# Scaling the softmax rows of query tiles 4 to 7 on two engines

**Profile.** One profiled execution on the slowest core, in us unless ns is written; L12 is line 12 of the kernel. 1 busy time (PEld: TensorE's weight loads), 2 busy tenths in 40 slices (PEclk: granted clock), 3 DMA queues, 4 the chain that ended last, 5 costly groups with the idle time before them and its releaser, 6 DMA issues. The chain is left out here.

```text
span 1309.3 us, 21542 instructions
## 1 busy us (share of the span) xinstructions
PE 1276.4 (97%) x8582; PEld 1239.5 (95%) x8582; DVE 707.1 (54%) x1386; ACT 441.8 (34%) x866; POOL 504.2 (39%) x543
## 2 busy tenths in 40 slices
PE   8999999999999999999999999899999999999997
PEld 8999999999999999989999999789999999998997
DVE  7457463456345443565334388456666666567145
ACT  7324232223222222343114332234443444336211
POOL 0344433525172426153665756412121222137422
PEclk9999999999999999999999999999999999999998
DMA  7231222222131211033423138912212211114412
GB/s 249 70 111 46 80 69 81 74 61 78 53 98 49 86 58 61 26 154 125 169 73 115 53 87 281 279 27 68 59 31 66 76 51 47 51 57 167 166 53 84
DMA packets 55507, 120.66 MB, mean 92 GB/s; under 512 B 12512, under 2 KB 30432, under 8 KB 55152
## 3 DMA queue, kind: packets, MB, share of 16 engines
q1 hardware_dynamic: 52400, 109.88, 25.6%
q0 software_dynamic: 2432, 8.78, 2.5%
q10 hardware_dynamic: 576, 0.63, 0.1%
HBM read 80.57 MB, written 35.89 MB: 89 GB/s over the span
## 5 line engine op out<-in xcount | busy, mean ns | idle before, releaser
L85 PE MATMUL psum<-act,fox_slot_hi 128*128 128x358 f32 (+1 forms) x552 | 183.4, 332 | 2.3 <-DVE act L1057 2.3
L86 PE MATMUL psum<-act,fox_slot_hi 128*128 128x358 f32 (+1 forms) x552 | 180.1, 326 | 0.0
L87 PE MATMUL psum<-act,fox_slot_lo 128*128 128x358 f32 (+1 forms) x552 | 180.0, 326 | 0.0
L1398 POOL TENSOR_SCALAR fox_rows<-fox_f_keys,fox_f_query 128x144 f32<-128x144 f32 (+3 forms) x64 | 51.4, 802 | 185.6 <-PE psum L723 182.4
L85 PEld LDWEIGHTS psum<-act,fox_slot_hi 128*128 128x128 f32 x552 | 104.2, 189 | 3.2 <-issue 3.0
L86 PEld LDWEIGHTS psum<-act,fox_slot_hi 128*128 128x128 f32 x552 | 104.2, 189 | 0.0
L87 PEld LDWEIGHTS psum<-act,fox_slot_lo 128*128 128x128 f32 x552 | 104.1, 189 | 0.0
L912 ACT ACTIVATE fox_rows<-fox_rows,fox_neg_max 128x144 f32<-128x144 f32 (+3 forms) x64 | 50.6, 791 | 103.2 <-DVE fox_neg_max L1147 102.3
L934 ACT ACTIVATE fox_pT_hi<-psum 128x512 fp32r<-128x512 f32 (+3 forms) x112 | 52.3, 504 | 92.9 <-PE psum L723 92.7
L85 PE MATMUL psum<-fox_slot_hi,act 128*128 128x256 f32 (+1 forms) x288 | 81.1, 282 | 0.0
L87 PE MATMUL psum<-fox_slot_hi,act 128*128 128x256 f32 (+1 forms) x288 | 81.0, 281 | 0.0
(11 more groups left out here) (417 smaller groups left out, 3937.2 us busy)
## 6 DMA issues: line engine op xcount, KB each, us to landing
out<-fox_key SPq DMA_DIRECT2D x8, 536.0 KB, 2.7
mix_resid<-in_xT SPq DMA_DIRECT2D x8, 536.0 KB, 3.9
resid_b<-mix_resid SPq DMA_DIRECT2D x8, 536.0 KB, 2.9
q_nope<-mla_nope SPq DMA_DIRECT2D x8, 536.0 KB, 4.9
mla_query<-q_nope SPq DMA_DIRECT2D x8, 536.0 KB, 3.9
mla_end_y<-resid_b SPq DMA_DIRECT2D x8, 536.0 KB, 5.9
fox_f_keys<-f_cum SPq DMA_DIRECT2D x8, 520.0 KB, 4.4
fox_stage<-in_fox_wg SPq DMA_DIRECT2D x8, 512.0 KB, 3.7
```

The source lines that it names most:

```text
L85: pe.matmul(out, lh, rh, start=start and k == 0, stop=False)
L86: pe.matmul(out, lh, rl, start=False, stop=False)
L87: last = pe.matmul(out, ll, rh, start=False, stop=stop and k == n - 1)
L1398: chain(pool.tensor_scalar(row[:, KEY_META:KEY_META + live], f_keys[h % 2][:, 0:live], 1.0, f_query[:, i + 1, h:h + 1], ALU.mult, ALU.add))
```

**Timings so far.**

- median of 3 runs: 1309.5 us (1309.05 to 1312.43)
- span of the profiled execution: 1309.3 us (the slowest and only core)
- mean granted TensorE clock: 0.993 of full speed
- TensorE busy: 1276.4 us, 97%
- VectorE busy: 707.1 us, 54%
- ScalarE busy: 441.8 us, 34%
- GpSimd busy: 504.2 us, 39%
- DMA: 120.66 MB, mean 92 GB/s

**Task.**

```python
def fox_core(q, k, v, fq, fk, mask):
    decay = jnp.swapaxes(fq, 1, 2)[:, :, :, None] - jnp.swapaxes(fk, 1, 2)[:, :, None, :]
    logits = jnp.einsum('bqhd,bkhd->bhqk', q, k).astype(jnp.float32) * (A_HEAD_DIM ** -0.5) + decay
    logits = jnp.where(mask, logits, NEG)
    p = jax.nn.softmax(logits, axis=-1).astype(v.dtype)
    return jnp.einsum('bhqk,bkhd->bqhd', p, v)

def mla_core(q_nope, q_rope, k_nope, k_rope, v, mask):
    logits = (jnp.einsum('bqhn,bkhn->bhqk', q_nope, k_nope)
              + jnp.einsum('bqhr,bkr->bhqk', q_rope, k_rope)).astype(jnp.float32) * MLA_SCALE
    ...
    p = jax.nn.softmax(logits, axis=-1).astype(v.dtype)
    return jnp.einsum('bhqk,bkhv->bqhv', p, v)
```

**Modification.** For tiles 4 to 7 of both layers, ScalarE scales the row up to column 512 (the first four key blocks) right after its exponential, once VectorE has taken the reciprocal; VectorE scales the columns from 512 on. TensorE waits for ScalarE's part before it transposes the first group, and for VectorE's part before the second and third. Tiles 0 to 3 stay as they were. The diff of the first layer; the second has the same edits, with `probs[n % 2]` in place of `rows[n % 3]`:

```diff
+WIDE_FROM, WIDE_CUT = 4, 4 * P
...
             def turn_probs(h, i, groups):
                 n = 8 * h + i
-                pe.wait_ge(probs_ready, n + 1)
                 if n == 0:
                     pe.wait_ge(zeroed, 1)
                 for g, blocks in list(enumerate(prob_groups(i)))[groups]:
+                    if i >= WIDE_FROM and g == 0:
+                        pe.wait_ge(first_scaled, (8 - WIDE_FROM) * h + i - WIDE_FROM + 1)
+                    else:
+                        pe.wait_ge(probs_ready, n + 1)
                     b = turn.bank((h, i, g))
...
+            def scale_first(h, i):
+                if i >= WIDE_FROM:
+                    n = 8 * h + i
+                    act.wait_ge(inv_done, n + 1)
+                    row = rows[n % 3][:, mla_pieces(i)[0]:WIDE_CUT]
+                    act.activation(row, row, ACT.Copy, scale=row_inv[:, n % 4:n % 4 + 1]).then_inc(first_scaled, 1)
...
                     if i < 7:
                         exp(h, i + 1)
+                        scale_first(h, i + 1)
...
-                row = rows[n % 3][:, first:first + used]
+                cut = WIDE_CUT if i >= WIDE_FROM else first
+                row = rows[n % 3][:, cut:first + used]
                 dve.tensor_scalar(row, row, row_inv[:, n % 4:n % 4 + 1], None, ALU.mult).then_inc(probs_ready, 1)
```

More of the change, by code:

```diff
@@ L336, in fox_layer @@
         turn_full, turn_rounded, turn_split = [sem("turn_full0"), sem("turn_full1")], sem("turn_rounded"), sem("turn_split")
-        scores_full, max_done, exp_done, inv_done, probs_ready = sem("scores_full"), sem("max_done"), sem("exp_done"), sem("inv_done"), sem("probs_ready")
+        scores_full, max_done, exp_done, inv_done, probs_ready, first_scaled = (
+            sem("scores_full"), sem("max_done"), sem("exp_done"), sem("inv_done"), sem("probs_ready"), sem("first_scaled"))
         decay_ready, f_loaded = sem("decay_ready"), [sem("f_loaded0"), sem("f_loaded1")]
@@ L1671, in latent_attention @@
         turn_rounded = sem("turn_rounded")
-        scores_full, max_done, exp_done, probs_ready, inv_done = sem("scores_full"), sem("max_done"), sem("exp_done"), sem("probs_ready"), sem("inv_done")
+        scores_full, max_done, exp_done, probs_ready, inv_done, first_scaled = (
+            sem("scores_full"), sem("max_done"), sem("exp_done"), sem("probs_ready"), sem("inv_done"), sem("first_scaled"))
         out_full, out_ready, out_stored = sem("out_full"), sem("out_ready"), [sem("out_stored0"), sem("out_stored1")]
@@ L2733, in exp, with scale_first @@
                                accum_out=row_sum[:, n % 4:n % 4 + 1]).then_inc(exp_done, 1)
+            def scale_first(h, i):
+                if i >= WIDE_FROM:
+                    n = 8 * h + i
+                    act.wait_ge(inv_done, n + 1)
+                    row = probs[n % 2][:, mla_pieces(i)[0]:WIDE_CUT]
+                    act.activation(row, row, ACT.Copy, scale=row_inv[:, n % 4:n % 4 + 1]).then_inc(first_scaled, 1)
             def turn_probs(h, i, groups):
@@ L2883, in rescale @@
                 dve.wait_ge(inv_done, n + 1)
-                row = probs[n % 2][:, first:first + used]
+                cut = WIDE_CUT if i >= WIDE_FROM else first
+                row = probs[n % 2][:, cut:first + used]
                 dve.tensor_scalar(row, row, row_inv[:, n % 4:n % 4 + 1], None, ALU.mult).then_inc(probs_ready, 1)
```

**Effect.** The kernel needs nearly the same time, 0.47% more.

| | before | after |
|---|---|---|
| median of 12 runs | 1311.69 us (1309.05 to 1313.44) | 1317.07 us (1313.91 to 1323.68) |
| ratio to before | | 1.0047 (95% interval 1.0031 to 1.0063) |
| span of the profiled execution | 1309.3 us | 1312.1 us |
| mean granted TensorE clock | 0.993 | 0.993 |
| VectorE busy | 707.1 us | 695.5 us |

The kernel is slower: by 0.47% in the ratio, with medians 5.4 us (0.41%) apart. Before had three runs when the prediction was made and has twelve here. The profiled execution of after is its shortest, at 1313.91 us, so its span lies nearer to that of before than the medians do. What the change did is therefore read from stretches of the two traces in which only the change differs: from the start of a layer's first transposition of scaled rows to the start of its last product with the values.

A forecast was written before the change was run, and what follows sets the result against it. The prediction took TensorE to set the end, so only its waits could shrink. Gains of 1.0 + 0.4 less a cost of 0.5 made about 1 us of 1309.5 us: 1308.5 us, between 1305.0 and 1311.5 us.

The forecast's parts named there:

- That TensorE sets the end: Attention of both layers: TensorE is busy almost without a break, with small softmax waits of 5.1 us and 0.9 us.
- VectorE's saved time is off its path: Both layers: a quicker scaling can win only in TensorE's waits; VectorE's busy time itself is off the path.
- The price of ScalarE's part, 0.62 us: Half of the tiles: ScalarE's scaling of about 400 columns, priced by its 400-column exponential at 0.62 us.
- the wait that was to stay in the other latent heads: Other latent heads: one wait of about 0.5 us stays, as ScalarE's rounding of transposed blocks stands behind its own scaling.
- I charge 0.5 us for the few places where the second is late: Latent tile 4: rounding moves to about 1007.0, first PSUM bank still free in time; 0.5 us charged for late second banks.
- The way to a slower kernel that the prediction named: Tile 4, all sixteen heads: 0.7 us delays reach TensorE with 0.4 us each, 6.4 us, 1316 us; slower by over 0.3%: 0.08.
- The gain of 0.4 us at the waits for scaled rows: Forgetting layer's transpositions: two waits for scaled rows total 0.9 us, of which half was given as gain, 0.4 in the sum.
- The gain of 1.0 us at the last latent tile: Last latent tile: scaling falls from 2.71 to about 1.65 us with 61% of columns; the 1.8 us wait behind it shrinks.

**Why the prediction was wrong.**

The prediction was 1308.5 us, within 1305.0 to 1311.5 us, as no measurable change. Measured were 1317.07 us and a ratio of 1.0047 (1.0031 to 1.0063).

The main cause of the loss is where the new instruction, ScalarE's scaling of up to 404 columns, stands in ScalarE's program order. It stands between the exponential of a tile and the rounding of what TensorE needs next, and it waits for VectorE's reciprocal. At three head starts of the forgetting layer the next head's first scores start 0.7 us later each, behind the low half of the query, and in the first head the transpositions of tile 5 start 0.6 us later behind a PSUM bank. With the same scaling moved behind these roundings in ScalarE's order, the work unchanged, the kernel took 1310.97 us, ratio 0.9994 (0.9976 to 1.0011), and the forgetting layer's stretch went from 509.61 to 506.58 us (505.42 us before the change). Of the 5.0 us that the two layers lost in the traces, this order accounts for 3.4 us.

Point by point:

- That TensorE sets the end, and that VectorE's saved time is off its path, was right: VectorE was busy 12 us less and the kernel did not get faster. The Trainium skill, page "Perfetto Trace Analysis", section "Optimizing Scalar/DVE Operations", says that offloading some work to ScalarE may make sense if VectorE is saturated. Here VectorE was busy for 54% of the span, and the measurement shows no gain in time.
- The price of ScalarE's part, 0.62 us, was right (0.631 us measured). So was the size of the wait that was to stay in the other latent heads, about 0.5 us (seven waits of 0.46 to 0.50 us), but not its reason: these waits stood there before the change too (0.46 to 0.47 us), when ScalarE scaled nothing.
- The step that failed was the cost: "I charge 0.5 us for the few places where the second is late". The prediction moved the rounding by 0.7 us at one place, tile 4 of a latent head, found that the first PSUM bank would still be free in time, and charged those 0.5 us for all the rest. At that place it held: the rounding came 0.64 us later, the low half 0.60 us, and the transpositions started on time. But it followed only the transposed blocks. Where a head ends in the forgetting layer, ScalarE also rounds the next head's query, behind the scaling, and at three of these places the reciprocal comes late, since VectorE has 2.20 us of the next keys' low halves ahead of it (1.28 us where GpSimd is idle): the rounding of the blocks came 1.44 us later, not 0.7 us, on a path that had 0.11 us of slack. The cost was 2.1 us at three head starts, 0.6 us in the forgetting layer's first head and 0.7 us in the latent layer's, in the place of 0.5 us for all.
- The way to a slower kernel that the prediction named (tile 4 of all sixteen heads, 0.4 us each, 1316 us) gave nearly the measured time by another path, and that is luck: of the sixteen heads only the forgetting layer's first shows the delay of the transposed blocks at tile 4 in full, and neither the three head starts nor the row maximum in the latent layer's first head were in it.
- The separate wait on TensorE between the first group of transpositions (ScalarE's part) and the second (VectorE's part) was not priced. With a single wait in its place the forgetting layer's stretch was 0.8 us shorter, too little to show in the median (1317.64 us).
- The gain of 0.4 us at the waits for scaled rows could not come: both stand at tile 3, which the change leaves as it was, and they stayed at 0.9 us.
- The gain of 1.0 us at the last latent tile failed, and the reading behind it was wrong. The longest wait, 1.8 us, was said to stand behind that tile's scaling, which takes 2.71 us from 1196.69 us on. It had ended 7 us earlier, at 1189.43 us, and stands behind the scaling of tile 5; at the last tile TensorE did not wait at all. The scaling of 640 columns at the last tile was to take 61% of 2.71 us, 1.65 us; it took 2.53 us.

The timeline of the last latent head, before the change:

```profile
1186.82 1.86 DVE L2885 TENSOR_SCALAR mla_probs<-mla_probs,mla_row_inv 128x784 f32<-128x784 f32 x1
...
1189.43 0.95 PE L2529 MATMUL psum<-ident,mla_probs 128*128 128x128 f32 x7 [1.85 <-DVE mla_pT_lo L2897]
```

The same head after it, scalings on VectorE beside GpSimd's subtractions:

```profile
1188.99 0.74 DVE L2912 TENSOR_SCALAR mla_probs<-mla_probs,mla_row_inv 128x384 f32<-128x384 f32 x1
...
1190.97 0.96 PE L2547 MATMUL psum<-ident,mla_probs 128*128 128x128 f32 x7 [0.41 <-DVE mla_pT_lo L2924]
...
1194.48 2.87 DVE L2912 TENSOR_SCALAR mla_probs<-mla_probs,mla_row_inv 128x512 f32<-128x512 f32 x1
...
1194.55 2.51 POOL L1919 TENSOR_TENSOR end_o_lo<-end_o,end_o_hi 128x1072 fp32r<-128x1072 f32 x1
...
1199.71 2.50 POOL L1919 TENSOR_TENSOR end_o_lo<-end_o,end_o_hi 128x1072 fp32r<-128x1072 f32 x1
...
1200.03 2.53 DVE L2912 TENSOR_SCALAR mla_probs<-mla_probs,mla_row_inv 128x640 f32<-128x640 f32 x1
...
1203.64 1.12 PE L2547 MATMUL psum<-ident,mla_probs 128*128 128x128 f32 x7 [0.92 <-DVE mla_pT_lo L2924]
```

At tile 5 the wait fell from 1.85 to 0.41 us, and TensorE gained 1.45 us, more than forecast. But the scaling of tile 6, 512 columns, now took 2.87 us where 912 columns had taken 1.67 us, and 0.49 us where no subtraction ran (at 888.70 us). It held up the last tile, where TensorE got a wait of 0.92 us that it did not have, and 1.3 us of the gain were lost again. So the scalings here are not set by their columns. The last forgetting head shows what ends them. The timeline before the change:

```profile
576.79 2.55 POOL L1434 TENSOR_TENSOR mix_o_lo<-act,mix_o_hi 128x1072 fp32r<-128x1072 f32 x1 [0.85 <-ACT mix_o_hi L944]
...
578.72 1.05 DVE L1157 TENSOR_SCALAR fox_rows<-fox_rows,fox_row_inv 128x784 f32<-128x784 f32 x1
```

The same scaling after it, with half the columns, and what TensorE waited for:

```profile
580.10 2.55 POOL L1448 TENSOR_TENSOR mix_o_lo<-act,mix_o_hi 128x1072 fp32r<-128x1072 f32 x1 [1.66 <-ACT mix_o_hi L956]
...
581.18 1.73 DVE L1171 TENSOR_SCALAR fox_rows<-fox_rows,fox_row_inv 128x384 f32<-128x384 f32 x1
...
583.65 0.52 PE L728 MATMUL psum<-ident,fox_rows 128*128 128x128 f32 x3 [1.40 <-DVE fox_pT_lo L1193]
```

Before, 784 columns met the last 0.6 us of a subtraction and took 1.05 us, ending 0.43 us after it. After, 384 columns met the last 1.5 us of the same subtraction and took 1.73 us, ending 0.26 us after it (582.91 against 582.65 us). So the length is set mainly by how much of GpSimd's instruction is left; the columns show only in the part behind its end. TensorE's wait for the bank grew from 0.72 to 1.40 us, which is the 0.68 us in the last head. With ScalarE's scaling moved behind the roundings it stayed: there 384 columns took 1.72 us, beside a subtraction from 577.96 to 580.49 us. The Trainium skill, page "SBUF — State Buffer", section "SBUF: two separate sides", says that VectorE and GpSimd share a port pair as an exclusive lock (VectorE where its instruction is in a two-port mode or has two inputs in SBUF): whichever starts first has it for its whole instruction, and the other blocks. These two scalings agree with it. By that rule the time to price a scaling by is the rest of GpSimd's instruction, 1.5 us here and 2.2 us at the last latent tile (1200.03 to 1202.21 us), and not a share of 2.71 us. One row fits less well: the scaling of 512 columns started at 1194.48 us, 0.1 us before one subtraction ended, and yet stood until the end of the next, at 1197.06 us. What decides between the two engines there is not shown.

The traces account for 5.0 us of the loss. In the forgetting layer, 4.2 us, the head starts, the first head, the last head and the separate wait make 2.1 + 0.6 + 0.7 + 0.8 = 4.2 us, less 0.2 us regained at the last tile, 4.0 us. In the latent layer, 0.8 us, the first head lost 0.7 us, the six after it some 0.2 us, and the last head regained 0.2 us. The last head's figure hangs on where GpSimd's subtractions fall: with one place to wait on TensorE the scaling of 384 columns took 2.04 us there, and 0.74 us in the changed kernel.

What stays open: with the change in the latent layer alone the kernel took 1314.79 us, ratio 1.0021 (1.0006 to 1.0037), though that layer's stretch grew by 0.7 us alone. In its trace 2.5 us of the 2.9 us over before lie between the two layers, where the program is the same; why the median lies so high was not explained.

**What to carry to other kernels.**

Work given to an idle engine is priced by what stands behind it in that engine's program order and by the wait that it brings along, not by the engine's busy share. Follow everything behind it to the engine that sets the end, at each kind of place in the loop (the middle of a head, its end, the first and the last), and put the new instruction behind the work that this engine needs first. Before a wait is counted as a gain, read from the trace which instruction it stands behind, and whether the change touches that one. Where the loss is some microseconds of a long kernel, compare the starts of the same instruction in the two traces: each step in their difference leads to its own cause, and a median does not.

**What the runs showed of the hardware that was not expected.**

A scaling on VectorE that meets a subtraction on GpSimd ends 0.2 to 0.6 us behind it: 384 columns took 1.73 us, 512 took 2.87 us and 640 took 2.53 us beside GpSimd, where 512 took 0.49 us alone. Fewer columns can take longer, if more of the subtraction is left. A subtraction on VectorE took 2.20 us beside GpSimd and 1.28 us with GpSimd idle. A second place to wait between two groups of transpositions cost TensorE about 0.09 us (0.16 us in place of 0.07 us), and ScalarE's scaling of 16 columns still took 0.31 us, against 0.63 us for 400.
